# Gate and up products of feed-forward chunks 2 to 9 with the weights stationary, so that the product arrives turned

**Profile.** The page is one execution under the profiler, slowest core; times in us unless marked ns, Lnnn a source line. Parts: engine busy times, 40 slices in busy tenths (PEclk is TensorE's granted clock), DMA queues, the critical chain, the costliest instruction groups (busy, mean ns, idle before and its releaser), DMA issues.

```text
span 1012.8 us, 12713 instructions
## 1 busy us (share of the span) xinstructions
PE 1005.8 (99%) x4780; PEld 827.3 (82%) x4780; DVE 613.7 (61%) x742; ACT 447.5 (44%) x524; POOL 41.8 (4%) x55
## 2 busy tenths in 40 slices
PE   9999999999999999999999999999999999999998
PEld 7888888888877888888888888888888888888887
DVE  5645455677688754545687454545788864545574
ACT  5534344256564543434356343434344553434441
POOL 0400000100001000000010000000210000000010
PEclk9999999999999999999999999999999999999999
DMA  9965656355236766555449656564467676565531
GB/s 297 289 220 170 207 170 209 114 183 182 93 122 212 249 209 206 167 205 167 164 144 315 207 168 206 167 210 160 135 202 235 214 246 209 166 208 168 200 125 42
DMA packets 129684, 191.47 MB, mean 189 GB/s; under 512 B 5448, under 2 KB 95816, under 8 KB 129520
## 3 DMA queue, kind: packets, MB, share of 16 engines
q1 hardware_dynamic: 126432, 180.11, 54.2%
q0 software_dynamic: 2928, 10.61, 3.1%
q10 hardware_dynamic: 288, 0.26, 0.1%
HBM read 189.90 MB, written 1.06 MB: 189 GB/s over the span
## 4 chain that ended last, share of the span: by engine, by line
PE 95%; DVE 3%; DMA 1%; ACT 0%; issue 0%; POOL 0%; SPq 0%; DVEq 0%
PE gu L400 20%; PE gu L402 20%; PE gu L401 20%; PE acc L400 9%; PE acc L402 9%; PE acc L401 9%; PE tp L495 4%; DVE g_lo L1153 1%; DMA rawB<-in_attn_w_out 1%; PE acc L686 1%; DMA ws_tok<-in_sgu_w_s 0%; DMA x_tok<-in_x 0%; PE gu L418 0%; PE gu L419 0%; PE gu L422 0%; PE acc L795 0%
## 5 line engine op out<-in xcount | busy, mean ns | idle before, releaser
L400 PE MATMUL gu<-g_hi,xT_hi 128*128 128x512 f32 x912 | 357.6, 392 | 0.0
L402 PE MATMUL gu<-g_hi,xT_lo 128*128 128x512 f32 x912 | 355.5, 390 | 0.0
L401 PE MATMUL gu<-g_lo,xT_hi 128*128 128x512 f32 x912 | 354.9, 389 | 0.0
L402 PEld LDWEIGHTS gu<-g_hi,xT_lo 128*128 128x128 f32 x912 | 171.2, 188 | 35.9
L400 PEld LDWEIGHTS gu<-g_hi,xT_hi 128*128 128x128 f32 x912 | 171.2, 188 | 35.1 <-issue 0.2
L401 PEld LDWEIGHTS gu<-g_lo,xT_hi 128*128 128x128 f32 x912 | 171.3, 188 | 34.6
L937 ACT ACTIVATE stage<-gu 128x256 f32<-128x256 f32 x88 | 33.7, 383 | 367.7 <-PE gu L402 367.7
L1153 DVE TENSOR_TENSOR g_lo<-rawA,g_hi 128x2048 fp32r<-128x2048 f32 (+2 forms) x66 | 141.4, 2145 | 77.9 <-ACT g_hi L860 77.7
L1289 DVE SCALAR_TENSOR_TENSOR stage<-stage,gu 128x256 f32<-128x256 f32 x88 | 37.0, 420 | 192.2 <-ACT stage L937 192.2
L1153 DVE TENSOR_TENSOR g_lo<-rawB,g_hi 128x2048 fp32r<-128x2048 f32 (+1 forms) x65 | 141.0, 2171 | 9.5 <-ACT g_hi L860 9.4
L400 PE MATMUL acc<-d_hi,hT_hi 128*128 128x512 f32 x352 | 144.8, 411 | 0.0
(11 more groups left out here) (179 smaller groups left out, 668.7 us busy)
## 6 DMA issues: line engine op xcount, KB each, us to landing
rawD<-in_ffn_w_down SPq DMA_DIRECT2D x44, 1024.0 KB, 4.9
rawA<-in_ffn_w_gate SPq DMA_DIRECT2D x42, 512.0 KB, 4.0
rawA<-in_ffn_w_up SPq DMA_DIRECT2D x42, 512.0 KB, 5.0
rawB<-in_ffn_w_gate SPq DMA_DIRECT2D x42, 512.0 KB, 4.4
rawB<-in_ffn_w_up SPq DMA_DIRECT2D x42, 512.0 KB, 5.5
rawA<-in_attn_w_in SPq DMA_DIRECT2D x12, 512.0 KB, 4.4
rawB<-in_attn_w_in SPq DMA_DIRECT2D x12, 512.0 KB, 5.0
rawA<-in_ple_w_gate SPq DMA_DIRECT2D x8, 512.0 KB, 4.8
```

Source lines behind the costliest of these rows:

```text
L400: pe.matmul(dst, hi[b], w_hi[b], start=first and b == 0, stop=False)
L401: pe.matmul(dst, hi[b], w_lo[b], start=False, stop=False)
L402: done = pe.matmul(dst, lo[b], w_hi[b], start=False, stop=last and b == len(hi) - 1)
```

**Old kernel.**

| | before |
|---|---|
| median of 3 runs | 1014.21 us (1013.97 to 1014.38) |
| the profiled execution | 1014.55 us |
| its span | 1012.8 us |
| TensorE products busy | 1005.8 us, 99% of the span |
| TensorE weight loads busy | 827.3 us, 82% |
| VectorE busy | 613.7 us, 61% |
| ScalarE busy | 447.5 us, 44% |
| TensorE's share of the chain that ended last | 95% |
| granted TensorE clock | 1.0 |
| HBM traffic | 189 GB/s over the span |

**Task.**

```python
def swiglu(x, w_gate, w_up, w_down):
    return (jax.nn.silu(x @ w_gate) * (x @ w_up)) @ w_down
...
    for i in range(DEPTH):                                  # DEPTH = 2
        x = layer_norm(DN_ALPHA * x + 0.5 * swiglu(x, ffn_w_gate[i, 0], ffn_w_up[i, 0], ffn_w_down[i, 0]), ...)
        m = mixer_attention(...) if i % 2 == 0 else mixer_sgu(...)
        x = layer_norm(DN_ALPHA * x + m, ...)
        x = layer_norm(DN_ALPHA * x + 0.5 * swiglu(x, ffn_w_gate[i, 1], ffn_w_up[i, 1], ffn_w_down[i, 1]), ...)
        x = x + jax.nn.sigmoid(x @ ple_w_gate[i]) * (p[i] @ ple_w_proj[i])
```

**Modification.** In chunks 2 to 9 of each feed-forward stage the two operands change places. A block of 128 columns of gate or up weights is held, and x is streamed: first the high and low part of all 256 tokens side by side (512 columns) against the high weights, then the high part alone (256 columns) against the low weights. `gu[0]` then holds the gate and `gu[1]` the up values with the hidden features on the partitions, each in two halves of 256 columns, which VectorE adds with a reduction. The result is already turned, so the transposes of these chunks are gone; silu, product and split go through `stage` in SBUF. `xT_hi` and `xT_lo` become two halves of one tile, `hT` has two slots of all 256 tokens, and the first and the last of the eight chunks stand outside the loop on TensorE.

```diff
-        xT_hi = sb("xT_hi", [P, KB, S], F32R)
-        xT_lo = sb("xT_lo", [P, KB, S], F32R)
+        xT = sb("xT", [P, KB, 2, S], F32R)
+        xT_hi, xT_lo = xT[:, :, 0, :], xT[:, :, 1, :]
...
-        hT_hi = sb("hT_hi", [P, 3, 2, P], F32R)
-        hT_lo = sb("hT_lo", [P, 3, 2, P], F32R)
+        hT_hi = sb("hT_hi", [P, 2, 2, S], F32R)
+        hT_lo = sb("hT_lo", [P, 2, 2, S], F32R)
...
-                    def chunk(c, cs):
-
-                        up(c, cs, 0)
-                        turn(c - 1, cs - 1, 1)
-                        down(c - 1, cs - 1, 0)
-                        up(c, cs, 1)
-                        turn(c, cs, 0)
-                        down(c - 1, cs - 1, 1)
+                    def features(c, cs, i_f, between):
+
+                        slot, banks = (g0 + cs) % 2, ((gu[0], P * i_f, gate_full), (gu[1], FC + P * i_f, g_done))
+                        for bank, at, _ in banks:
+                            for b in range(KB):
+                                if i_f == 0 and at == 0 and b % 4 == 0:
+                                    pe.wait_ge((high_a, high_b)[b // 4], g0 + c)
+                                pe.matmul(bank[:, :], g_hi[:, slot, b, at:at + P],
+                                          xT[:, b, :, :].rearrange("p i t -> p (i t)"), start=b == 0, stop=False)
+                            if i_f == 0 and at == 0 and between is not None:
+                                between()
+                        for bank, at, signal in banks:
+                            for b in range(KB):
+                                if i_f == 0 and at == 0 and b % 4 == 0:
+                                    pe.wait_ge((split_a, split_b)[b // 4], g0 + c)
+                                done = pe.matmul(bank[:, 0:S], g_lo[:, slot, b, at:at + P], xT[:, b, 0, :],
+                                                 start=False, stop=b == KB - 1)
+                            done.then_inc(signal, 1)
+
+                    def feature_chunk(c, cs, between=None):
+
+                        for i_f in range(2):
+                            if i_f == 0 and isinstance(c, int) and c == FM_FIRST:
+                                for bank in range(2):
+                                    pe.wait_ge(gu_taken[bank], u0 + FM_FIRST)
+                            else:
+                                sums = (m0 - 2 * FM_FIRST) + 2 * c + i_f
+                                pe.wait_ge(gate_sum, sums)
+                                pe.wait_ge(up_sum, sums)
+                            features(c, cs, i_f, between)
+                            if isinstance(c, int) and c == FM_FIRST:
+                                down_turned(c - 1, turn_1 if i_f else t0 + c - 1, i_f)
+                            else:
+                                if i_f == 0:
+                                    pe.wait_ge(h_ready, (m0 - 2 * FM_FIRST) + 2 * c)
+                                down(c - 1, cs - 1, i_f)
...
+                    if k == P_PHASE:
+                        feature_chunk(FM_FIRST, FM_FIRST, lambda: turn(u0 + 1, turn_1, 1))
+                    else:
+                        turn(u0 + 1, turn_1, 1)
+                        feature_chunk(FM_FIRST, FM_FIRST)
+                    with pe.Fori(0, (FM - 2) // 2) as r:
                         for e in range(2):
-                            chunk(r * 2 + (2 + e), 2 + e)
+                            feature_chunk(r * 2 + (FM_FIRST + 1 + e), FM_FIRST + 1 + e)
+                    feature_chunk(FM_LAST, FM_LAST)
...
+                    def feature_chunk(c, cs):                                   # ScalarE
+                        m = (B["m"] - 2 * FM_FIRST) + 2 * c
+                        for i_f in range(2):
+                            hi_g_into(c + (g0 + 1), (g0 + cs + 1) % 2, i_f)
+                            act.wait_ge(gate_sum, m + i_f + 1)
+                            act.activation(stage[:, i_f, 0:S], stage[:, i_f, 0:S], ACT.Silu).then_inc(act_done, 1)
+                            if i_f == 0:
+                                hi_d(c + d0, (d0 + cs) % 2)
+                            act.wait_ge(h_full, m + i_f + 1)
+                            copy(hT_hi[:, cs % 2, i_f, :], stage[:, i_f, S:2 * S]).then_inc(h_high, 1)
...
+                    def feature_chunk(c, cs):                                   # VectorE
+                        m, slot = (B["m"] - 2 * FM_FIRST) + 2 * c, (g0 + cs + 1) % 2
+
+                        for i_f in range(2):
+                            gates, h = stage[:, i_f, 0:S], stage[:, i_f, S:2 * S]
+                            lo_g_into(c + (g0 + 1), slot, i_f)
+                            dve.wait_ge(gate_full, m + i_f + 1)
+                            dve.tensor_reduce(gates, gu[0][:, :].rearrange("p (i t) -> p t i", i=2), AXX, ALU.add).then_inc(gate_sum, 1)
+                            dve.wait_ge(g_done, 2 * c + (2 * g0 + i_f + 1))
+                            dve.tensor_reduce(h, gu[1][:, :].rearrange("p (i t) -> p t i", i=2), AXX, ALU.add).then_inc(up_sum, 1)
+                            dve.wait_ge(up_sum, m + i_f + 1)
+                            dve.wait_ge(act_done, 2 * c + (a0 + i_f + 1))
+                            dve.scalar_tensor_tensor(out=h, in0=h, scalar=0.5, in1=gates, op0=ALU.mult, op1=ALU.mult)\
+                                .then_inc(h_full, 1)
+                            if i_f == 0:
+                                lo_d(c + d0, (d0 + cs) % 2)
+                            dve.wait_ge(h_high, m + i_f + 1)
+                            low(hT_lo[:, cs % 2, i_f, :], h, hT_hi[:, cs % 2, i_f, :]).then_inc(h_ready, 1)
```

More of the change, by code:

```diff
@@ L48 @@
 SGU_ORDER = [2, 3, 0, 1]
+FM_FIRST, FM_LAST = 2, NCH - 2
+FM = FM_LAST - FM_FIRST + 1
 PAIR = [(0, 0), (1, 0), (0, 1), (1, 1)]
@@ L98, with last_use @@
 P_PHASE = 6
-def p_use(k, c, h):
-    return 1 if k == P_PHASE and c >= 2 - h else 0
+def last_use(k):
+    return FM_FIRST + (1 if k == P_PHASE else 0)
 def phase_bases():
-    per = {"ffn": dict(g=NCH, d=NCH, u=NCH, t=NCH + 2, v=NCH + 2, a=2 * NCH, x=4, r=4, ln=1),
+    per = {"ffn": dict(g=NCH, d=NCH, u=NCH - FM, t=NCH - FM + 2, v=NCH - FM + 2, a=2 * NCH, x=4, r=4, ln=1, m=2 * FM),
            "attn": dict(g=9, d=0, u=6, t=6 + HEADS + 1, v=3, a=0, x=8, r=4, ln=1),
@@ L115, in phase_bases @@
            "ple": dict(g=2, d=1, u=2, t=2, v=2, a=4, x=4, r=0, ln=0)}
-    now = dict(g=0, d=0, u=0, t=2, v=2, a=0, x=0, r=0, ln=0)
+    now = dict(g=0, d=0, u=0, t=2, v=2, a=0, x=0, r=0, ln=0, m=0)
     out = []
@@ L119, in phase_bases @@
         out.append(dict(now))
-        now = {k: now[k] + per[kind][k] for k in now}
+        now = {k: now[k] + per[kind].get(k, 0) for k in now}
         if len(out) - 1 == P_PHASE:
@@ L270, in build @@
         last_front = sem("last_front")
+        gate_full, gate_sum, up_sum, h_full, h_high, h_ready = (
+            sem("gate_full"), sem("gate_sum"), sem("up_sum"), sem("h_full"), sem("h_high"), sem("h_ready"))
         high_half = sem("high_half")
@@ L305, in outputs_of @@
         def outputs_of(g, b):
-            src = heads_out[g][b].rearrange("p (n t) -> p n t", t=P)
+            src = heads_out[g][b].rearrange("p (b h t) -> p b h t", b=2, t=P)
             hi, lo = ((oT_hi, oT_lo), (xT_hi, xT_lo))[g]
             blocks = slice(4 * g + 2 * b, 4 * g + 2 * b + 2)
-            return (src[:, :, ::-1] if g == 0 else src,
-                    hi[:, blocks, :].rearrange("p b (h t) -> p (b h) t", t=P),
-                    lo[:, blocks, :].rearrange("p b (h t) -> p (b h) t", t=P))
+            if g == 0:
+                src = src.rearrange("p b h t -> p (b h) t")[:, :, ::-1]
+                return (src, hi[:, blocks, :].rearrange("p b (h t) -> p (b h) t", t=P),
+                        lo[:, blocks, :].rearrange("p b (h t) -> p (b h) t", t=P))
+            return (src, hi[:, blocks, :].rearrange("p b (h t) -> p b h t", t=P),
+                    lo[:, blocks, :].rearrange("p b (h t) -> p b h t", t=P))
         @block.sync
@@ L551, in up, with turn @@
                         g_product(g0 + c, (g0 + cs) % 2, h, gu[h][:, :], operand_wait, between)
-                    def turn(c, cs, h):
-                        pe.wait_ge(gu_taken[h], u0 + c + 1)
-                        transposes(h, t0 + c + p_use(k, cs, h), [stage[:, h, FC + P * b:FC + P * b + P] for b in range(2)])
+                    m0, last_t, turn_1 = B["m"], t0 + last_use(k), t0 + last_use(k) - 1
+                    def turn(c, use, h):
+                        pe.wait_ge(gu_taken[h], c + 1)
+                        transposes(h, use, [stage[:, h, FC + P * b:FC + P * b + P] for b in range(2)])
@@ L557, in down @@
                     def down(c, cs, h, js=(0, 1)):
-                        pe.wait_ge(tp_taken[h], t0 + c + (2 if k == P_PHASE and cs >= 1 else 1))
                         if k == 0 and cs == 0 and h == 1:
                             pe.wait_ge(bias_sb, 1)
-                        at = 2 if h == 1 and cs == NCH - 1 else h
```

(101 more changed lines are left out.)

**After the run.** Change in run time: -0.74%.

| | before | after |
|---|---|---|
| median of 6 runs each | 1014.1 us | 1006.5 us (1005.99 to 1006.87) |
| ratio of after to before, 95% interval | | 0.9926 (0.9916 to 0.9936) |
| the profiled execution, its span | 1014.55, 1012.8 us | 1006.04, 1004.3 us |
| one loop chunk (two halves), from start to start | 16.83 us | 16.57 us |

A forecast was written before the change was run, and what follows sets the result against it. The prediction took TensorE to bound the feed-forward stages: 16 us for removed turns less 6.3 us for narrow products, a net gain near 9.7 us, with 1 us allowed for waits, gave 1005.5 us, range 1002.5 to 1011 us.

The forecast's parts named there:

- A turn with the hitch behind it: TensorE, feed-forward stages: each turn and the slow start behind it costs about 0.25 us; removing 64 saves 16 us.
- A pair of narrow products: TensorE, chunks 2 to 9: two 256-column products cost 0.012 us more than one wide product; 512 pairs add 6.3 us.
- VectorE's 11 us in a chunk stay hidden: VectorE, changed chunks: with four reductions of 0.69 us each it carries some 11 us of 16.5 us, hidden behind TensorE.
- 1 us for waits where the form changes: Chunks 2 and 10: an allowance of 1 us in all for waits at the change of form.
- the strongest way to the slower side: VectorE, held by a 2.29 us weight split, sums late; TensorE idles 0.7 us at 64 blocks: 1049 us; slower 0.08.

**Why the prediction was nearly right, and which term was too small.**

The forecast was 1005.5 us in a range of 1002.5 to 1011, and 1006.5 was measured: direction, mechanism and range held, and the gain was 7.6 us in place of 8.6. In part that closeness is luck: one term was 2 us too small, and the 1 us allowed for waits was more than was needed, which took some of it back.

**The main cause.** TensorE sets the pace, with its products one behind the other, so the gain is what TensorE's own row of products lost in length. With the 64 turns of the loop left out of the old kernel, and its other products on TensorE as they were, it took 998.2 us against 1014.0: the turns were worth 15.8 us. The changed kernel takes 1006.5, 8.3 us more than that: this is what the narrow products (256 columns each, into which a third of the wide ones, of 512, are split) give back. That they do it without the rest of the change is shown by a run of the old form without turns, in which eight of the 24 wide products of each half chunk were split into two of 256 columns: 1005.75 us, 7.5 us of the 8.3, and half a chunk of 8.29 us, to the hundredth that of the changed kernel (8.16 with no product split, 8.41 before). The 0.75 us that are left are little more than the scatter of single runs; some 0.3 of them is one wait, told below.

**A turn with the hitch behind it costs 0.25 us, 16 us for all: right.** Measured 15.8 us, 0.247 each. In the trace of before, with the turn at 127.64, the products behind it start so:

```profile
127.78 0.48 PE L400 MATMUL acc<-d_hi,hT_hi 128*128 128x512 f32 x1
128.09 0.39 PE L401 MATMUL acc<-d_lo,hT_hi 128*128 128x512 f32 x1
128.32 0.40 PE L402 MATMUL acc<-d_hi,hT_lo 128*128 128x512 f32 x1
```

The second starts 0.45 us behind the turn; less one product at full pace, 0.2265, that is 0.22 us for the two transposes. Those behind it are then 0.03 us late in all. Without the turns the twelve take 2.72 us, 36 products fill the 8.16 us of a half chunk, and the hitch is gone.

**A pair of narrow products costs 0.012 us more than a wide one, 6.3 us for 512 pairs: too small, and the step that failed.** (Its own factors, 0.012 and 512, give 6.1; it wrote 6.3.) The pairs themselves cost about that: sixteen narrow products take 1.91 us, eight wide ones 1.81, 0.10 in a block and, unrounded, 6.3 us in 64 blocks. What the sum left out is the slow start that the narrow products leave to those behind them: the twelve products with the down weights take 2.75 us in place of 2.72, unrounded 0.029 more, and 64 times that is 1.8 us. Together 8.1 us by the timeline, 8.3 by the measured times. The prediction had counted a hitch behind the turns as saved, and did not ask whether the new narrow products would leave one at the same place. The row it took the price from, twelve products of 256 columns at the end of the kernel, could not show it, since nothing stands behind them. In the trace of before, 24 products of 256 columns in the attention stage (with a held block of 8 columns, not 128) do have wide ones behind. TensorE's timeline there:

```profile
210.96 0.28 PE L402 MATMUL acc<-xT_hi,wf_lo 128*8 128x256 f32 x1
211.07 0.40 PE L400 MATMUL gu<-g_hi,xT_hi 128*128 128x512 f32 x1
211.31 0.40 PE L401 MATMUL gu<-g_lo,xT_hi 128*128 128x512 f32 x1
211.54 0.39 PE L402 MATMUL gu<-g_hi,xT_lo 128*128 128x512 f32 x1
...
213.82 0.39 PE L400 MATMUL gu<-g_hi,xT_hi 128*128 128x512 f32 x1
```

There too the first wide products begin 0.23 to 0.24 us apart, and twelve of them take 2.75 us (213.82 - 211.07): the 0.03 us could have been read before the change.

The Trainium skill, page TensorE: Matmul & The Clock Gate, section Back-to-back issue gap, gives an isolated product a fixed part of about 2.5 ns at the higher clock, and says itself that in a stream of weight loads and products both set the distance; by the 2.5 ns 512 more products would cost an estimated 1.3 us. The rows here, at a granted clock of 1.0, differ, and they decide: 0.2265 us for 512 columns and 0.119 for 256 leave about 0.012 us in a run of equal products, weight load included, that does not go with the columns.

**VectorE's 11 us in a chunk stay hidden: right.** Its reductions take 691 ns (0.69 was estimated), it is busy 11.17 us in the 16.57 us of a chunk, and the up sum ends 1.85 us before the block that needs it. With the reductions replaced by shorter copies, half a chunk stayed at 8.29 us. With two transposes put back into the changed kernel, behind each block of gate and up products of seven of the eight chunks, the time rose 13.2 us, 0.235 for each pair: nothing on TensorE hides behind VectorE.

**1 us for waits where the form changes: larger than needed.** One such wait is seen, some 0.3 us at chunk 2 of the first stage, where weights came late from memory. It is the one place where the strongest way to the slower side that the prediction named, sums late behind a weight split, came true; in no other block of the four stages did TensorE stop, and the stages behind the first gained 2.0 us and more each.

**What to carry to other kernels.**

Where one engine's products follow one another without a gap, price a change by the distances between their starts, and price what stands behind a product of a new shape as well as the product itself: a row at the end of a stream tells only half. Splitting a product into two of half the columns cost 0.012 us a pair here, plus 0.03 us for each run of them. If narrow products have to be, keep them together: set one by one between wide ones, the same products made this kernel 7 us slower. And read an average over the loop: with the transposes put back, neighbouring half chunks took 8.50 and 8.53 us, and one alone would have spoken for the wrong price.

**What was not expected of the hardware.**

A wide product behind a short one is slower than one behind another wide one, with its weight load overlapped and the granted clock at 1.0 in both. Behind sixteen narrow products, or behind two transposes, the first down products stand 0.23 to 0.24 us apart before they are back at 0.2265; with narrow and wide ones in turn a wide one takes about 0.236 us each time. The extra time is not a fixed part of each narrow product: the first one behind wide products takes 0.113 us (median over the loop's blocks), half of a wide one, and the others of the run 0.119 to 0.120. Nor do a turn's hitch and the narrow products' slow start add up: behind both, twelve down products take 2.81 and 2.86 us alternately, behind transposes alone 2.83. What inside TensorE holds them back, the supply of instructions, the weight loads or something else, no run here tells, and it stays open.
